# Output bias of a conditioned decoder layer: from matmuls to accumulating transfers, with a reordered second tile and end

### What does this kernel compute?

```python
def reference(x, c, w_ada, ...):
        mod = jax.nn.silu(c) @ w_ada + b_ada
        shift, scale, gate = jnp.split(mod, 3, axis=-1)
        h = layer_norm(x) * (1.0 + scale[:, None, :]) + shift[:, None, :]
        proj = h @ w_in + b_in
        # u_a, z_a (mixer A: pooling sums), glu_b, z_b (mixer B: convolution of 31 taps)
        ...
        y_a = y_a.reshape(...) * ls_pool * jax.nn.silu(z_a)
        ...
        y_b = (v @ w_pw + b_pw) * jax.nn.silu(z_b)
        y = jnp.concatenate([y_a, y_b], axis=-1) @ w_out + b_out
        x = layer_norm(DEEPNORM_ALPHA * x + gate[:, None, :] * y) * ln_post_g + ln_post_b
    return x
```

### What does the change do?

The ninth matmul of each group is gone. The bias, times gate and divided by alpha, is built once on all 128 partitions as bf16 (`bpre`), and GpSimd issues for each row block one DMA that adds it to the loaded x in place (`add_bias`: bf16 source, f32 destination). `residual` waits for that DMA instead of the load. The DMAs stand behind the second and the fourth pooling sum of an iteration; the loads of the first two row blocks are issued ahead of two stores. In the second tile the four `lnv_out` move ahead of `za_out`. At the end, the reciprocal root of row block 3 of tile 6 moves from GpSimd to ScalarE and VectorE, that of block 2 ahead of an `affine`, and the last two residuals go ahead of the scaling by g and b.

```diff
-        boutst = gpbt[0:1, D:2 * D]
+        boutst = gpbt[:, D:2 * D]
+        def biased(n):
+            return ("d_b%d" % (n % NF), 16 * (n // NF + 1)) if n < 4 * (NT - 1) else ("d_bl%d" % (n % 4), 16)
...
                 if 0 < k < NT - 1:
                     load_x(nx + 3)
+                if b >= 0:
+                    load_f(4 * b)
+                    load_f(4 * b + 1)
                 if b >= 1:
                     store(4 * (b - 1) + 2)
                     store(4 * (b - 1) + 3)
                 if b >= 0:
-                    for s in range(4):
-                        load_f(4 * b + s)
+                    load_f(4 * b + 2)
+                    load_f(4 * b + 3)
...
-                e.dma_start(out=boutst, in_=rows[1:2, :]).then_inc(S["d_bout"], 16)
+                e.dma_start(out=boutst, in_=rows[1:2, :].broadcast_to([128, D])).then_inc(S["d_bout"], 16)
...
-                    e.matmul(bk[:], lhsT=lhs, rhs=wout[:, kc, h * 512:(h + 1) * 512], start=(kc == 0), stop=False)
-                e.matmul(bk[:], lhsT=onesbf[:], rhs=bprow[:, h * 512:(h + 1) * 512],
-                         start=False, stop=True).then_inc(S["op"], 1)
+                    ins = e.matmul(bk[:], lhsT=lhs, rhs=wout[:, kc, h * 512:(h + 1) * 512],
+                                   start=(kc == 0), stop=(kc == 7))
+                ins.then_inc(S["op"], 1)
...
                     if k > 1:
                         norm_x(nx + 2)
+                    if k == 1:
+                        for j in range(4):
+                            lnv_out(b, j)
                     for j in range(4):
                         za_out(k, j)
                     if k == 1:
-                        for j in range(4):
-                            lnv_out(b, j)
                         norm_x(nx + 2)
...
             final(4 * (b - 1) + 2)
+            std_f(4 * (b - 1) + 3)
             final(4 * (b - 1) + 3)
-            std_f(0)
+            std_f(4 * b)
             final(4 * b)
-            std_f(1)
+            std_f(4 * b + 1)
             final(4 * b + 1)
-            std_f(2)
-            std_f(3)
+            std_f(4 * b + 2)
+            std_f(4 * b + 3)
...
+                sem, cnt = biased(n)
                 e.wait_ge(S["op"], 8 * b + i + 1)
                 e.wait_ge(S[sem], cnt)
...
-                    e.tensor_tensor(out=bprow[0:1, h * 512:(h + 1) * 512], in0=gate[0:1, h * 512:(h + 1) * 512],
-                                    in1=boutst[0:1, h * 512:(h + 1) * 512], op=ALU.mult).then_inc(S["bprow"], 1)
+                    e.scalar_tensor_tensor(out=bpre[:, h * 512:(h + 1) * 512], in0=gate[:, h * 512:(h + 1) * 512],
+                                           scalar=1.0 / ALPHA, in1=boutst[:, h * 512:(h + 1) * 512],
+                                           op0=ALU.mult, op1=ALU.mult).then_inc(S["bpre"], 1)
...
                     residual(k, 0)
+                    rs_last(4 * b + 3)
                     residual(k, 1)
                     residual(k, 2)
-                    rs_last(0)
+                    rs_last(4 * k)
                     residual(k, 3)
                     residual(k, 4)
-                    rs_last(1)
+                    rs_last(4 * k + 1)
                     residual(k, 5)
+                    residual(k, 6)
+                    rs_last(4 * k + 2)
+                    residual(k, 7)
                     last_times_g(2)
-                    residual(k, 6)
-                    rs_last(2)
+                    last_times_g(3)
                     last_plus_b(2)
-                    residual(k, 7)
-                    last_times_g(3)
-                    rs_last(3)
+                    rs_last(4 * k + 3)
                     last_plus_b(3)
...
+            def add_bias(n):
+                ft, _, _, _, _, _, sem, cnt, _, _ = fslot(n)
+                if n == 0:
+                    e.wait_ge(S["bpre"], 2)
+                e.wait_ge(S[sem], cnt)
+                e.dma_start(out=ft, in_=bpre[:], accum_op=ALU.add).then_inc(S[biased(n)[0]], 16)
...
                 window_sums(k, 1)
                 if more and k > 0:
                     rs_x(nx + 3)
+                if b >= 0:
+                    add_bias(4 * b)
+                    add_bias(4 * b + 1)
                 window_sums(k, 2)
                 window_sums(k, 3)
+                if b >= 0:
+                    add_bias(4 * b + 2)
+                    add_bias(4 * b + 3)
...
             b = NT - 1
+            for n in range(4 * b, 4 * b + 3):
+                add_bias(n)
             rs_f(4 * (b - 1))
             affine(4 * (b - 1))
+            add_bias(4 * b + 3)
             rs_f(4 * (b - 1) + 1)
+            rs_f(4 * (b - 1) + 2)
             affine(4 * (b - 1) + 1)
-            rs_f(4 * (b - 1) + 2)
             affine(4 * (b - 1) + 2)
-            rs_f(4 * (b - 1) + 3)
             affine(4 * (b - 1) + 3)
             affine(4 * b)
             affine(4 * b + 1)
```

More of the change, by code:

```diff
@@ L53 @@
     "csq", "std", "lnv", "f_std", "fin",
-    "init", "bzero", "repi", "wconv", "bmask", "modcol", "rep", "gate", "bprow", "fold", "htm", "htv", "l_mv", "l_nm",
+    "init", "repi", "wconv", "bmask", "modcol", "rep", "gate", "bpre", "fold", "htm", "htv", "l_mv", "l_nm",
     "pooled", "cvo", "var", "rstd", "cnorm", "vh", "v", "yb", "ya", "opev", "f_mv", "f_nm", "timesg", "affd",
@@ L152, in build_nc @@
         colt = sb("colt", [128, NCOL], F32)
-        bprow = sb("bprow", [128, D], BF16)
+        bpre = sb("bpre", [128, D], BF16)
         gpbt = sb("gpbt", [128, 2 * D], F32)
@@ L499, in out_proj @@
                         e.wait_ge(S["fold"], 8)
-                        e.wait_ge(S["bprow"], 2)
                 bk = take("op", b, i)
@@ L686, in final, with std_f @@
                 e.activation(out=ft, in_=ft, func=AF.Identity, bias=nm, scale=rs).then_inc(S["fin"], 1)
-            def std_f(i):
-                _, _, mv, ve_, _, _, _, _, _, _ = fslot(4 * (NT - 1) + i)
-                e.wait_ge(S["f_mv"], 4 * (NT - 1) + i + 1)
+            def std_f(n):
+                _, _, mv, ve_, _, _, _, _, _, _ = fslot(n)
+                e.wait_ge(S["f_mv"], n + 1)
                 e.activation(out=ve_, in_=mv[:, 1:2], func=AF.Sqrt, bias=epst[:], scale=1.0).then_inc(S["f_std"], 1)
@@ L931, in residual @@
                 n, h = 4 * b + i // 2, i % 2
-                ft, st, mv, _, _, _, sem, cnt, _, last = fslot(n)
+                ft, st, mv, _, _, _, _, _, _, last = fslot(n)
                 half = ft[:, h * 512:(h + 1) * 512]
+                sem, cnt = biased(n)
                 e.wait_ge(S["op"], 8 * b + i + 1)
@@ L945, in residual, with rs_last @@
                     e.bn_aggr(out=mv, in_=st.rearrange("p a b -> p (a b)")).then_inc(S["f_mv"], 1)
-            def rs_last(i):
-                _, _, mv, ve_, rs, nm, _, _, _, _ = fslot(4 * (NT - 1) + i)
-                e.wait_ge(S["f_std"], i + 1)
+            def rs_last(n):
+                _, _, mv, ve_, rs, nm, _, _, _, _ = fslot(n)
+                e.wait_ge(S["f_std"], n - 4 * (NT - 1) + 2)
                 e.reciprocal(out=rs, in_=ve_).then_inc(S["f_rs"], 1)
-                if i < 2:
-                    e.wait_ge(S["f_rs"], 4 * (NT - 1) + i + 1)
-                    e.wait_ge(S["f_mv"], 4 * (NT - 1) + i + 1)
+                if n < 4 * (NT - 1) + 2:
+                    e.wait_ge(S["f_rs"], n + 1)
+                    e.wait_ge(S["f_mv"], n + 1)
                     e.tensor_scalar(out=nm, in0=mv[:, 0:1], scalar1=rs, scalar2=-1.0,
@@ L982, in gate_row @@
                 e.wait_ge(S["d_bout"], 16)
-                e.wait_ge(S["bzero"], 1)
                 for h in range(2):
-                    e.tensor_tensor(out=bprow[0:1, h * 512:(h + 1) * 512], in0=gate[0:1, h * 512:(h + 1) * 512],
-                                    in1=boutst[0:1, h * 512:(h + 1) * 512], op=ALU.mult).then_inc(S["bprow"], 1)
+                    e.scalar_tensor_tensor(out=bpre[:, h * 512:(h + 1) * 512], in0=gate[:, h * 512:(h + 1) * 512],
+                                           scalar=1.0 / ALPHA, in1=boutst[:, h * 512:(h + 1) * 512],
+                                           op0=ALU.mult, op1=ALU.mult).then_inc(S["bpre"], 1)
             def fold(kc):
@@ L1001, in dve @@
             e.tensor_copy(out=blk[:].rearrange("p (a b) -> p a b", b=NC16), in_=blkf).then_inc(S["init"], 1)
-            e.memset(bprow[:], 0.0).then_inc(S["bzero"], 1)
             e.tensor_reduce(out=repi, in_=identf.rearrange("p (q c) -> p c q", c=NC16), axis=AX.X,
```

### What did one profiled run look like?

The page is one execution under the profiler, slowest core; times in us unless marked ns, Lnnn a source line. Parts: engine busy times, 40 slices in busy tenths (PEclk is TensorE's granted clock), DMA queues, the critical chain, the costliest instruction groups (busy, mean ns, idle before and its releaser), DMA issues.

```text
span 585.4 us, 12485 instructions; the slowest of 8 cores (571.6 to 585.4 us)
## 1 busy us (share of the span) xinstructions
PE 513.2 (88%) x4121; PEld 264.2 (45%) x4121; DVE 363.5 (62%) x562; ACT 290.4 (50%) x385; POOL 328.9 (56%) x360
## 2 busy tenths in 40 slices
PE   0048999998999999898999999999999999889980
PEld 0043446443744464345544464446444644544430
DVE  3885725766678444863588166934784386544867
ACT  3333277342547455646545754756574757317140
POOL 6321152104738951786448952885388639854684
PEclk9987999998999999999999999999999999979995
DMA  8999999991642692358724782269226622645013
GB/s 167 198 169 175 218 242 168 183 259 40 113 105 86 169 245 46 72 147 268 94 38 116 257 171 36 97 217 231 34 87 200 152 34 78 199 163 109 38 72 144
DMA packets 68177, 82.50 MB, mean 141 GB/s; under 512 B 29937, under 2 KB 52081, under 8 KB 67986
## 3 DMA queue, kind: packets, MB, share of 16 engines
q1 hardware_dynamic: 57794, 64.46, 42.4%
q0 software_dynamic: 10320, 17.24, 17.8%
HBM read 64.57 MB, written 16.78 MB: 139 GB/s over the span
## 4 chain that ended last, share of the span: by engine, by line
PE 68%; DMA 8%; issue 6%; ACT 5%; DVE 5%; POOL 4%; SPq 2%; DVEq 0%; ACTq 0%; POOLq 0%
PE pF L437 42%; PE pF L505 11%; DMA win<-w_in 7%; PE pF L459 6%; PE pF L482 4%; ACT hT L637 2%; SPq L351 1%; PE pF L506 1%; ACT arena L679 1%; SPq L345 1%; PE pF L471 1%; PE pF L468 1%; ACT fball L686 1%; DMA arena<-arena 1%; POOL fball L1236 1%
## 5 line engine op out<-in xcount | busy, mean ns | idle before, releaser
L437 PE MATMUL pF<-hT,win 128*128 128x512 bf16 x1280 | 282.6, 382 | 7.3 <-DMA win<-w_in 6.0
L437 PEld LDWEIGHTS pF<-hT,win 128*128 128x128 bf16 x1280 | 125.1, 98 | 159.8 <-issue 12.7
L505 PE MATMUL pF<-wout,arena 128*128 128x512 bf16 x448 | 108.2, 385 | 0.0
L1236 POOL TENSOR_TENSOR fball<-fball,gpbt 128x1024 f32<-128x1024 f32 x28 | 67.2, 2401 | 6.2 <-ACT fball L686 6.2
L615 ACT ACTIVATE xn<-xin,lstat 128x1024 bf16<-128x1024 f32 x29 | 36.1, 1245 | 66.1 <-POOL lstat L1187 64.6
L1238 POOL TENSOR_TENSOR fball<-fball,gpbt 128x1024 f32<-128x1024 f32 x28 | 66.3, 2367 | 4.0
L686 ACT ACTIVATE fball<-fball,fstat 128x1024 f32<-128x1024 f32 x28 | 34.6, 1237 | 66.6 <-POOL fstat L1197 66.6
L505 PEld LDWEIGHTS pF<-wout,arena 128*128 128x128 bf16 x448 | 43.5, 99 | 51.5 <-issue 3.1
L887 DVE SCALAR_TENSOR_TENSOR arena<-scr,ubuf 128x512 bf16<-128x512 f32 x32 | 24.2, 755 | 60.8 <-POOL scr L1208 35.7
L1208 POOL TENSOR_TENSOR scr<-ubuf 128x527 f32<-128x527 f32 x32 | 33.9, 1061 | 38.1 <-DVE arena L887 24.1
L1193 POOL TENSOR_SCALAR fstat<-fstat 128x1 f32<-128x1 f32 x28 | 6.2, 222 | 79.8 <-DVE fstat L945 78.6
(11 more groups left out here) (141 smaller groups left out, 661.4 us busy)
## 6 DMA issues: line engine op xcount, KB each, us to landing
fball<-x SPq DMA_DIRECT2D x30, 512.0 KB, 7.6
xin<-x SPq DMA_DIRECT2D x29, 512.0 KB, 9.1
y<-fball SPq DMA_DIRECT2D x28, 512.0 KB, 2.9
win<-w_in POOLq DMA_DIRECT2D x5, 1024.0 KB, 50.2
v<-vsrc SPq DMA_DIRECT2D x64, 68.0 KB, 2.6
arena<-arena SPq DMA_DIRECT2D x64, 64.0 KB, 2.4
wout<-w_ada POOLq DMA_DIRECT2D x4, 512.0 KB, 17.9
arena<-w_ada POOLq DMA_DIRECT2D x4, 512.0 KB, 28.2
```

Source lines behind the costliest of these rows:

```text
L437: ins = e.matmul(bk[:], lhsT=win[:, kc, m * 128:(m + 1) * 128], rhs=hT[:, kc, :], start=(kc == 0), stop=(kc == 7))
L505: e.matmul(bk[:], lhsT=lhs, rhs=wout[:, kc, h * 512:(h + 1) * 512], start=(kc == 0), stop=False)
L1236: chain(e.tensor_tensor(out=ft, in0=ft, in1=gpbt[:, 0:D], op=ALU.mult))
```

### How fast was the old version?

| | before |
|---|---|
| median of 3 runs | 585.48 us (584.92 to 585.97) |
| the profiled execution: its time, its span | 586.98 us, 585.4 us |
| TensorE matmul busy | 513.2 us (88%) |
| VectorE busy | 363.5 us (62%) |
| GpSimd busy | 328.9 us (56%) |
| ScalarE busy | 290.4 us (50%) |
| chain that ended last, by engine | TensorE 68%, DMA 8%, issue 6%, ScalarE 5%, VectorE 5%, GpSimd 4% |
| software DMA queue, hardware DMA queue | 17.24 MB, 64.46 MB |

### Did it help?

Slower: a run takes 4.7% more time than it did.

The changed kernel takes 621.17 us (median of 4 runs, 612.96 to 628.72) against 585.73 us of the kernel before in the same session. Runs in which a die was held at a lower clock, here two of the four, are left out of the ratio here and of all later ones, some of which rest on few runs and have wide intervals. The other two (612.96 and 616.03 us) give a ratio of 1.0467 (95% interval 1.041 to 1.0524), so the changed kernel is slower by 4.7%. The forecast was 570 us, 2.7% faster.

A forecast was written before the change was run, and what follows sets the result against it. The prediction took TensorE to bound the tiles. Gains of 9 us in the tiles, 3 us in the second tile and 3.5 us at the end sum to 15.5 us, so 570 us, range 562 to 581 us.

The forecast's parts named there:

- A bias matmul costs 0.21 us of TensorE's stream, 13.4 us in all: TensorE's output groups: 1.94 us apart, eight matmuls taking 1.73 us, so each bias matmul costs 0.21 us; 64 cost 13.4 us.
- In steady tiles, much of that turns into the wait for sigmoids; 9 us are kept: Six steady tiles: much of 7.6 us given up can become TensorE's wait for ScalarE's sigmoids; 9 us counted as kept.
- The second tile wins 3 us, since the normalization now comes first: Second tile: TensorE's pointwise matmuls waited 3.9 us for the normalization, which now comes first; 3 us gained.
- The new order of the end wins 3.5 us: After TensorE's end: GpSimd's shorter chain and residuals first help VectorE, held 2.9 us by ScalarE's root; 3.5 us gained.
- The sum without the transfers: Whole kernel: 9 + 3 + 3.5 = 15.5 us gained, giving 570 us, with no term for the accumulating transfers.
- The accumulating transfers cost nothing in the likeliest case: GpSimd's 32 accumulating transfers: no row shows what one costs, and the 15.5 us sum holds no term for them.
- The other side: Transfers hold GpSimd and DMA engines some 3 us each; TensorE waits 3 us more in seven tiles; about 590 us; slower 0.10.

### Why was the prediction wrong?

The main cause of the slowdown: the accumulating transfers run on the 16 DMA engines that also carry the loads of x and, behind them, the transposing transfers that make the next tile's hT (the normalized x, transposed for the input projection). GpSimd issues four in each iteration, one for each row block. The first pair comes while five loads of x are being issued ahead of the transposes (in one tile the loads from 412.6 us, the pair at 415.8 us, the transposes from 418.8 us), the second pair some 12 us later. ScalarE's wait for hT rises from 27.0 us before to 62.2 us; with the 32 transfers left out and all else as changed it is 24.2 us, and the kernel takes 0.9648 of the time before instead of 1.0467. With all the transfers kept and only the transposes moved ahead of the five loads, the wait is 26.1 us and the ratio 0.9814 (0.9627 to 1.0002).

Point by point:

- **A bias matmul costs 0.21 us of TensorE's stream, 13.4 us in all.** Right. TensorE ended the eight groups of the last tile, 64 matmuls, in 13.98 us after, where eight groups at 1.94 us took 15.5 us before.
- **In steady tiles, much of that turns into the wait for sigmoids; 9 us are kept.** About right in size, and to be read with the transfers left out. There, as medians of eight cores, the time from the first of the six waits for hT to the last fell from 303.8 to 301.5 us, although 8.4 us of bias matmuls are gone from those five tiles (40 times 0.21 us); the stretch from there to TensorE's end fell from 95.9 to 90.4 us. Together 7.8 us. TensorE's wait for the sigmoids rose by 3.4 us (0.7 to 4.1 us, medians of eight cores), so it accounts for about half of the 6.1 us that did not come back; where the rest went is not shown.
- **The second tile wins 3 us, since the normalization now comes first.** Right. With the transfers left out, the hT of its end came 3.7 us earlier (158.4 to 154.8 us, medians of eight cores), and TensorE's wait of 3.9 us for the normalization is gone.
- **The new order of the end wins 3.5 us.** Too much: from TensorE's end to the end of the span 16.8 us became 16.2 us with the transfers left out, so 0.7 us by the unrounded medians of eight cores, and 15.9 us with them. VectorE did the residuals without being held, but then both of its scalings by g ran beside GpSimd's affine work, at 2.28 and 3.35 us (in the changed kernel) instead of 3.08 and 1.29 us.
- **The sum without the transfers.** By the medians of the spans it was 12.0 us (576.6 to 564.5 us), where 15.5 us were forecast; by the ratio, which goes by slowest cores, it was 3.5%, or 16 to 25 us. The forecast lies between the two, so the terms of the sum were about right as a whole.
- **The accumulating transfers cost nothing in the likeliest case.** This is the step that failed. The forecast said that no row shows what one costs, and had no term for them in its sum. They cost 41.7 us by the medians of the eight cores' spans (606.2 us with them, 564.5 us without). The residual's wait for them is indeed tiny, 1.2 us in the whole run. The price fell on other transfers: a transposing transfer landed in 7.8 us (median) instead of 4.8 us before, and the five steady tiles took 335.3 us, 6.8 us more for each than the 301.5 us without the transfers. That mean hides two cases. Four of the five periods grew from some 60 us to 68.0 to 69.3 us, by 7.8 to 8.7 us; the fifth, in which only two loads stand ahead of the transposes and not five, and in which the second pair came when the transposes had been issued, grew from 59.0 to 60.1 us with all its transfers kept.
- **The other side: the transfers hold the DMA engines for some 3 us each, and the kernel takes about 590 us; slower had a chance of 0.10.** It named the right chain, pooling sums apart: DMA engines, transposes, the convolution's chain, TensorE. Its sum does not come out: seven times 3 us on top of 570 us makes 591 us, and with the 9 us of the tiles lost as well, as it said, 600 us. And it took 3 us a tile, where four of five periods grew by some 8.3 us. What could have warned was there before the change. ScalarE already waited 27.0 us for the transposes, so they had no slack; and the stretch ahead of them was full of DMA. The windows of before show that (length us, then busy time of each engine; at the end TensorE's granted clock, the DMA engines' share and GB/s):

```profile
377.00:391.00 14.00, 14.00 (x66) 6.35 (x65) 7.16 (x13) 4.91 (x7) 12.89 (x12) 1.00 0.55 156
391.00:408.00 17.00, 17.00 (x271) 11.21 (x270) 7.17 (x12) 11.04 (x16) 11.51 (x15) 1.00 1.09 279
408.00:438.00 30.00, 30.00 (x149) 13.69 (x146) 24.19 (x37) 20.77 (x25) 17.34 (x21) 1.00 0.23 56
```

In the 17 us up to 407.87 us, where ScalarE takes up hT, the DMA engines were already full, at a share of 1.09; in the 30 us behind it they were idle for three quarters. Four transfers of 2.2 us each (from the software queue's share with and without them), 8.9 us of all engines, were put into the full stretch. The same stretch in the changed kernel:

```profile
403.00:418.00 15.00, 14.95 (x70) 6.78 (x70) 3.42 (x7) 9.85 (x13) 13.50 (x16) 1.00 0.82 263
418.00:441.00 23.00, 20.97 (x290) 12.97 (x289) 9.68 (x15) 5.21 (x9) 12.16 (x14) 1.00 1.08 200
441.00:475.00 34.00, 25.10 (x105) 10.62 (x109) 24.29 (x37) 20.66 (x25) 18.61 (x20) 0.90 0.24 59
```

The full stretch grew to the 23 us up to 441 us, and the idle one stayed idle. The first pair ahead of the transposes is not enough for the harm: with the transposes moved ahead of the five loads it was still issued 2.9 us before them (in one tile), and the wait stayed at 26.1 us. The second pair is nearly harmless when the transposes are on time, since it then comes after they have been issued: with the first pair left out the wait stayed at 29.0 us, and the ratio was 0.978 (0.9544 to 1.0016). In the changed kernel the transposes are late, and the second pair (at 427.45 us) falls among them too. That this feeds the delay is argued from the timelines and was not tried apart; one tile speaks for it, the one with the first pair left out in which the second pair (at 212.55 us) was issued while the transposes (from 204.11 us, for 11.77 us) still were, and where the wait was 11.11 us, against 6.78 us without any transfer.

The Trainium skill, page "DMA: Bandwidth & Descriptors", section "Issuing engines are not separate DMA queues", says that transfers started by any engine run on the same 16 DMA engines and interleave. The traces agree: transfers issued by GpSimd changed how long SyncE's took to land, 7.8 us for a transpose with them and 4.9 us with them left out.

### What carries over to other kernels?

Work that leaves the busiest engine for DMA is not free because its own result is waited for nowhere: look at which other transfers share those microseconds, and which of them the critical chain already waits for. Read the DMA share by stage and not as a mean (0.61 over the five steady tiles after hides stretches of 1.08 and 0.24), and put added transfers into the empty stretch, or the urgent transfers ahead of the bulk ones in the queue; here the second was tried, and with it half of the added transfers came behind the transposes. And when a matmul is taken from a chain of six that hides another engine's chain, count what that other chain still needs: of 8.4 us in the five steady tiles 2.3 us came back.

### What did the runs show that was not expected?

- An accumulating transfer that writes 512 KB in SBUF held all 16 DMA engines for 2.2 us against 1.6 us for one that writes the same bytes plainly (by the software queue's share of the span with and without 32 of them), and landed in 7.7 us against 5.5 us (medians, under contention). By the Trainium skill, page "DMA: Bandwidth & Descriptors", section "Anatomy of one DMA — SWDGE (gpsimd) path", a transfer takes 2.0 us and its bytes over 436 GB/s, which would be an estimate of 3.2 us; both measured times are longer, and the measurement decides here.
- Issuing one of these transfers kept GpSimd for 1.03 us in its record (median; 25.1 us for 28 of them together, as the records of a pair overlap). That was not what cost: with each transfer over half the columns the issues are as many and as long, and half of the cost was gone (1.006 of the time before, against 1.0467 with whole rows and 0.9648 without transfers).
- The waits cost twice. After TensorE stood idle for 7.31 us, its granted clock was 0.50 for the next 3.1 us (from 446.3 us on), the lower of the clock's two levels (1.2 GHz), and 1.00 after that, the higher one (2.4 GHz). The first 64 matmuls of the input projection, 62 of them recorded, took 15.7 us (446.38 to 462.11 us), where 64 took 13.98 us in the kernel before, at 1.00.
